# First modulation by feature halves: one half as matrix columns, one half accumulated

## The chip, the cores and the metric

The kernel runs on one core of a Trainium2 chip. The metric is the device time of one execution in microseconds (us); lower is better. Engines are TensorE (PE, with PEld for its weight loads), VectorE (DVE), ScalarE (ACT), GpSimd (POOL) and SyncE (SP); SP, ACT and POOL also issue DMAs, each on a queue of its own.

## The reference, cut to what matters

A two-layer transformer stage (four mixers and two feed-forward blocks over 256 tokens of 1024 features). Only its start is touched: the modulation of the first layer norm's output and the input product of the first mixer (multi-head latent attention). In short:

```
m     = silu(c) @ mod_w[0] + mod_b[0]        # c: 1024 values, mod_w[0]: 1024 x 6144
shift = m[0:1024];  scale = m[1024:2048]     # the first 2048 columns: "group 0"
h     = x * (1 + scale) + shift              # 256 tokens x 1024 features
proj  = h @ w_in                             # w_in: 1024 x 576 = q rank 256 | kv rank 256 | rope 64
c_q   = rms_norm(proj[:, :256]);  c_kv = rms_norm(proj[:, 256:512])
q     = c_q @ w_uq  ...                      # and so on through the mixer
```

All arithmetic is in float32; products are made from high and low parts (float32r) of both operands.

## The kernel before, in words

Everything is written out by hand, one program for each engine; semaphores order them. Each engine runs its program strictly in order, and so does each DMA queue's issuer.

**Weights.** `weight_stream` lists the weights as chunks (256 columns, for the input product); each chunk is two *units* of up to 1024 elements per partition. SP loads a chunk into one of three `raw` slots once the slot's last low parts are written (`w_lo_ready`). ACT's `ahead` rounds a unit to its high part (L1054), VectorE's `ahead` subtracts to get the low part (L1549), and TensorE multiplies three times (high by high, low by high, high by low: L528 to L530). There are six unit buffers. The input product of the first mixer has chunks `("mla_in", 0..2)` for q, kv and rope columns; each has two units, rows 0 to 511 and 512 to 1023 of the weights.

**Modulations.** `modulation_stream` lists 88 chunks of 128 rows of the modulation matrices in groups of eight; VectorE's `modulate` (L1563) multiplies a chunk by the values of silu(c) for its 128 rows (L1576) or multiplies and accumulates (L1579) into `modsum`, over 128 partitions. TensorE's `fold` (L587) turns the sums by sixteen transposes (L600), VectorE reduces them (L1597), adds the bias and makes coefficients. Group 0 (chunks 0 to 7, 128 x 2048, 1 MB each) is the shift and scale above. Chunks 0 and 1 are loaded by POOL (`modulation`, L463), 2 to 5 by SP into the `raw` slots and `vv`, 6 and 7 by POOL; chunk 8 starts group 1, which POOL issues after the bias expansion (L478) that waits for ACT's `bias_row` (L1288).

**The start, engine by engine.** SP (L414): c, identity, positions, constants, buckets, chunks 2 to 5, x, some small loads, then the weights, the first three each after a chunk has been summed out of its slot. TensorE (L773): turns c, turns the parameters (L782), turns x (L789, sixteen transposes), the bias product (L795), `fold(0)`, then the chunks of `mla_in`. ACT (L1255): silu(c), seventeen parameter DMAs (L1276), copies of parameters and of x, `bias_row`, six units of weights, then the high parts of h (L1064) one 128-feature row tile at a time. VectorE (L1897): the eight accumulations with the rotary angles (L1885) between them, the fold's reductions, coefficients, unit 0's low part, then for eight row tiles h (L1625) and its low part (L1632).

**After it.** Squares of q and kv ranks (L1299) are summed by TensorE (L812), rooted on ACT (L1306), inverted on VectorE (L1929), scaled (L1932) and split (L1310, L1937); then TensorE starts the product `uq` (L839) and the mixer goes on. In VectorE's order chunk 8 is summed between the input products, chunk 9 after the split at L1937.

Of the kernel before, what the change touches and what calls it, by code (L numbers as in the profile page):

```python
# [16 lines left out]
P = 128  # L17
D = 1024
KT = D // P
# [94 lines left out]
def weight_stream(w):  # L114
# [66 lines left out]
def modulation_stream(w):  # L181
# [16 lines left out]
    for g in range(len(groups)):  # L198
        rows(g, groups[g])
    return out  # L200


def build(nc, w, consts, out):
# [5 lines left out]
    mods = modulation_stream(w)  # L209
# [8 lines left out]
    for n, (key, parts, _) in enumerate(chunks):  # L218
        count[n % RAW] += 16 * {"uq": 2, "wax": 1}.get(key[0], len(parts))
        landed.append(count[n % RAW])  # L220


    early = range(MODRAW, MODRAW + RAW + 1)
# [9 lines left out]
    with ExitStack() as ctx:  # L233
# [80 lines left out]
        mod_width = [max(sum(src.shape[1] for src, _ in parts) for h, _, parts in mods if h == g) for g in range(NG)]  # L314
# [49 lines left out]
        def unit_ap(ring, u):  # L364
            n = u // 2
            half_len = length[n] // 2
            return ring[:, (u % UNITS) * UL:(u % UNITS) * UL + half_len]
# [9 lines left out]
        def raw_unit(u):  # L377
            n = u // 2
            half_len = length[n] // 2
            return raw[:, n % RAW, (u % 2) * half_len:(u % 2 + 1) * half_len]  # L380
# [25 lines left out]

        def early_slot(n):
            return raw[:, n - MODRAW, :] if n < MODRAW + RAW else vv[:, 0:2048]
# [5 lines left out]
        def _(sp):  # L414
            for i, name in enumerate(("c", "c_2")):
                sp.dma_start(prow[8 * i:8 * i + 8, 0:P],
                             w[name].rearrange("a (n q) -> (a n) q", q=P)).then_inc(sem("c_in"), 16)
            sp.dma_start(cst[:, C_ID:C_ID + P], consts[:, C_ID:C_ID + P]).then_inc(sem("ident_in"), 16)
            sp.dma_start(pos_i, w["positions"].broadcast_to([P, S])).then_inc(sem("pos_in"), 16)
            sp.dma_start(posq_i[:, :], w["positions"][0].rearrange("(t p) -> p t", p=P), allow_slow_non_contiguous=True).then_inc(sem("pos_in"), 16)  # L420
            sp.dma_start(cst[:, P:C_BUCKET], consts[:, P:C_BUCKET]).then_inc(sem("const_in"), 16)
            sp.dma_start(prob[0:BUCKETS + 1, 0:2 * S],
                         consts[0:BUCKETS + 1, C_BUCKET:C_END]).then_inc(sem("buckets_in"), 16)
            for n in early:
                sp.dma_start(early_slot(n), mods[n][2][0][0]).then_inc(sem(f"mod_early{n}"), 16)
            sp.dma_start(x[:, :].rearrange("p (t f) -> p t f", t=2),
                         w["x"][0].rearrange("(t p) f -> p t f", p=P)).then_inc(sem("x_in"), 16)
            sp.dma_start(sinks[:, :], w["attn_sinks_2"].broadcast_to([P, 8])).then_inc(sem("attn_in"), 16)
            for i in range(2):
                sp.dma_start(bf[8 * i:8 * i + 8, :], w["attn_b_f_2"].rearrange("a b -> b a"), allow_slow_non_contiguous=True).then_inc(  # L430
                    sem("attn_in"), 16)
            for n, (key, parts, width) in enumerate(chunks):
                if n < RAW:
                    sp.wait_ge(sem("mod_summed"), early[n] + 1)
                else:
                    sp.wait_ge(sem("w_lo_ready"), 2 * (n - RAW) + 2)
                dst = raw[:, n % RAW, 0:length[n]].rearrange("p (k c) -> p k c", c=width)
                rows = row_tiles[n] // 2
                for i, (src, at) in enumerate(parts):
                    if key[0] == "uq":  # L440
                        to = dst[:, i // 2, at:at + 4 * src.shape[3]].rearrange("p (h c) -> p h c", h=4)
                        sp.dma_start(to, src[:, 0]).then_inc(sem(f"w_in{n % RAW}_{i // 2}"), 16)
                    elif key[0] == "wax":
                        sp.dma_start(dst[:, i * rows:(i + 1) * rows, :], src).then_inc(sem(f"w_in{n % RAW}_{i}"), 16)
                    else:
                        for j in range(2):
                            sp.dma_start(dst[:, j * rows:(j + 1) * rows, at:at + src.shape[2]],
                                         src[:, j * rows:(j + 1) * rows]).then_inc(sem(f"w_in{n % RAW}_{j}"), 16)
            for t in range(2):
# [10 lines left out]
        def _(pool):  # L460
            pool.memset(ones[:, :], 1.0).then_inc(sem("ones"), 1)

            def modulation(a, b):  # L463
                for n in range(a, b):
                    slot = mod_slot[n]
                    if n > MODRAW:
                        last = n - MODRAW if n - MODRAW not in early else slot
                        pool.wait_ge(sem("mod_summed"), last + 1)
# [50 lines left out]
        def _(pe):  # L519
# [256 lines left out]
            pe.wait_ge(sem("const_in"), 16)  # L776
            pe.wait_ge(sem("buckets_in"), 16)
            pe.wait_ge(sem("ones"), 2)
# [5 lines left out]
            ins.then_inc(sem("params_turned"), 1)  # L784
            pe.wait_ge(sem("x_in"), 16)
            for m in range(KT):
                for t in range(2):
# [3 lines left out]
                ins.then_inc(sem("x_turned"), 1)  # L791

            pe.wait_ge(sem("c_act"), 1)
            pe.wait_ge(sem("relb_in"), 16)
            pe.matmul(bank[3][0:8, :], relb[:, :], prob[0:BUCKETS + 1, 0:2 * S], start=True,  # L795
                      stop=True).then_inc(sem("bias_turned"), 1)
            pe.wait_ge(sem("cols_ready"), 5)
            fold(0, (2, 0))


            for j in range(2):
                columns_chunk(("mla_in", j), bank[j], (h_hi, h_lo), e=None if j else 0)
            pe.wait_ge(sem("fold_summed"), 4)
            pe.wait_ge(sem("bias_row"), 1)
            for j in range(2):
                if j:
                    columns_chunk(("mla_in", 2), bank[2], (h_hi, h_lo), 64)
# [6 lines left out]
                ins.then_inc(sem("c_summed"), 1)  # L814
            pe.wait_ge(sem("kr_copied"), 1)
# [228 lines left out]
        def _(act):  # L1044
# [210 lines left out]
            act.wait_ge(sem("c_turned"), 1)  # L1255
            act.activation(c_act, bank[3][:, 0:16], ACT.Silu).then_inc(sem("c_act"), 1)

# [8 lines left out]
            for b, rows in enumerate(PB):  # L1266
                at = 0
                for name, n in rows:
# [9 lines left out]
                    at += n  # L1278
            act.wait_ge(sem("params_turned"), 1)
# [10 lines left out]
            ahead(AHEAD)  # L1290
            for m in range(KT):
                act.wait_ge(sem("h_full"), m + 1)
                h_high(0, m, qz)
# [3 lines left out]
            for j in range(2):  # L1297
                product("mla_in", j)
# [233 lines left out]
        def _(dve):  # L1532
# [30 lines left out]
            def modulate(count):  # L1563

                for n in range(mod_n[0], mod_n[0] + count):
# [5 lines left out]
                    src = early_slot(n) if n in early else modraw[:, slot, 0:width]  # L1571
                    dve.wait_ge(sem(f"mod_early{n}" if n in early else f"mod_in{slot}"), mod_landed[n])
# [326 lines left out]
            dve.wait_ge(sem("c_act"), 1)  # L1899
            modulate(3)  # L1900
            dve.wait_ge(sem("pos_in"), 16 * 2)
            dve.wait_ge(sem("const_in"), 16)
# [316 lines left out]
```

## Time and profile before

| | us |
|---|---|
| median of 3 runs | 961.73 (961.27 to 964.24) |
| profiled execution, whole time | 962.43 |
| profiled execution, span of the trace | 960.6 |
| TensorE busy, share of the span | 847.3 (88%) |
| VectorE busy | 739.9 (77%) |
| ACT busy | 521.8 (54%) |

Busy time is the time in which an engine has an instruction in work. The chain of waits follows, back from the last instruction, what released each step; a number and an engine in such a row tell when the step began and how long it lasted. A stretch has its own limit, so the first 110 us are read by themselves. `x2` behind a row counts instructions; the granted clock of TensorE is a share of its full speed, 0.50 being 1.2 GHz and 1.00 being 2.4 GHz.

### The profile page before, as it was taken

The page shows a single profiled execution, that of the slowest core. Times are in us where ns is not written, and L with a number is a line of the kernel's source. Part 1 is how long each engine was busy: PE and PEld are TensorE (multiplying, and loading weights), DVE is VectorE, ACT ScalarE, POOL GpSimd, SP SyncE. Part 2 cuts the span into 40 slices and gives each one's busy share as a digit, 9 for nine tenths or more (in the row PEclk, how much of TensorE's full clock was granted, in tenths as well). Part 3 has the DMA queues.
Part 4 walks back from the last instruction along what each step waited for, and adds up shares of the span by engine and source line. Part 5 has one row for each costly group of instructions (what it writes and reads, how often), then busy time and mean ns, then how long its engine had stood idle before and what let it go on. Part 6 is the DMA issues. An engine that isn't in the chain of part 4 may idle for free.

```text
span 960.6 us, 14972 instructions
## 1 busy us (share of the span) xinstructions
PE 847.3 (88%) x5749; PEld 779.3 (81%) x5749; DVE 739.9 (77%) x1153; ACT 521.8 (54%) x897; POOL 76.7 (8%) x118
## 2 busy tenths in 40 slices
PE   0487698999999999997999999999798999999946
PEld 0277577999899988996789999999678999789935
DVE  3879777888788778877778888676778857789675
ACT  0355555654444557456474345544465867664962
POOL 1000100001000000023000022010000000000200
PEclk9888899999999999999899999999889999999979
DMA  8877645677979665985746789987354775457411
GB/s 330 294 222 249 233 152 198 213 248 277 335 255 333 247 220 203 379 320 171 287 161 233 270 264 289 278 234 247 132 154 131 227 257 172 136 174 222 154 66 44
DMA packets 122678, 216.31 MB, mean 225 GB/s; under 512 B 12235, under 2 KB 97975, under 8 KB 115440
## 3 DMA queue, kind: packets, MB, share of 16 engines
q1 hardware_dynamic: 106828, 134.79, 42.2%
q0 software_dynamic: 12960, 72.46, 21.9%
q10 hardware_dynamic: 2820, 8.11, 2.4%
q8 instruction: 46, 0.75, 0.3%
q14 instruction: 24, 0.20, 0.1%
HBM read 214.18 MB, written 1.15 MB: 224 GB/s over the span
## 4 chain that ended last, share of the span: by engine, by line
PE 59%; DVE 22%; ACT 9%; issue 6%; DMA 3%; SPq 0%; DVEq 0%; ACTq 0%
PE bank L528 11%; PE bank L529 11%; PE bank L530 11%; PE bank L534 7%; PE bank L535 7%; PE bank L536 7%; DVE w_lo L1549 5%; DVE modsum L1579 3%; DMA raw<-in_mod_w 2%; ACT w_hi L1054 2%; ACT kk L1121 1%; DMA modraw<-in_mod_w 1%; PE bank L654 1%; PE bank L600 1%; DVE kk L2140 1%
## 5 line engine op out<-in xcount | busy, mean ns | idle before, releaser
L528 PE MATMUL bank<-h_hi,w_hi 128*128 128x256 f32 (+2 forms) x1184 | 340.6, 288 | 15.0 <-DVE h_lo L1702 8.6
L1549 DVE TENSOR_TENSOR w_lo<-raw,w_hi 128x1024 fp32r<-128x1024 f32 (+1 forms) x250 | 292.5, 1206 | 75.4 <-ACT w_hi L1054 74.9
L529 PE MATMUL bank<-h_lo,w_hi 128*128 128x256 f32 (+2 forms) x1184 | 336.3, 284 | 0.0
L530 PE MATMUL bank<-h_hi,w_lo 128*128 128x256 f32 (+2 forms) x1184 | 336.1, 284 | 0.0
L1054 ACT ACTIVATE w_hi<-raw 128x1024 fp32r<-128x1024 f32 (+1 forms) x250 | 249.2, 1028 | 80.5 <-PE bank L530 28.8
L528 PEld LDWEIGHTS bank<-h_hi,w_hi 128*128 128x128 f32 (+2 forms) x1184 | 227.4, 192 | 21.1 <-issue 17.8
L529 PEld LDWEIGHTS bank<-h_lo,w_hi 128*128 128x128 f32 (+2 forms) x1184 | 227.3, 192 | 1.3 <-issue 0.5
L530 PEld LDWEIGHTS bank<-h_hi,w_lo 128*128 128x128 f32 (+2 forms) x1184 | 227.2, 192 | 0.2
L534 PE MATMUL bank<-w_hi,o_hi 128*128 128x512 f32 x312 | 126.7, 406 | 18.4 <-DVE o_lo L2083 13.9
L535 PE MATMUL bank<-w_lo,o_hi 128*128 128x512 f32 x312 | 123.2, 395 | 0.0
L536 PE MATMUL bank<-w_hi,o_lo 128*128 128x512 f32 x312 | 123.1, 395 | 0.0
L1579 DVE SCALAR_TENSOR_TENSOR modsum<-modraw,small,modsum 128x2048 f32<-128x2048 f32 (+1 forms) x45 | 90.7, 2016 | 6.0 <-DMA modraw<-in_mod_w 3.0
L534 PEld LDWEIGHTS bank<-w_hi,o_hi 128*128 128x128 f32 x312 | 59.6, 191 | 31.4 <-ACT kk L1511 14.0
L536 PEld LDWEIGHTS bank<-w_hi,o_lo 128*128 128x128 f32 x312 | 59.5, 191 | 13.1
L535 PEld LDWEIGHTS bank<-w_lo,o_hi 128*128 128x128 f32 x312 | 59.7, 191 | 11.9 <-issue 0.7
L470 POOL DMA_DIRECT2D modraw<-in_mod_w x52 | 28.0, 538 | 387.2 <-DVE modsum L1579 136.4
L1245 ACT ACTIVATE kk<-kk 128x512 f32<-128x512 f32 x22 | 13.9, 632 | 71.9 <-DVE kk L1850 71.9
L470 POOL DMA_DIRECT2D modraw<-in_ada_w x32 | 17.5, 547 | 386.3 <-DVE modsum L1579 201.7
L1579 DVE SCALAR_TENSOR_TENSOR of<-modraw,small,of 128x2048 f32<-128x2048 f32 (+1 forms) x21 | 41.9, 1995 | 4.0 <-DMA modraw<-in_mod_w 1.5
L1251 ACT ACTIVATE o_hi<-kk 128x512 fp32r<-128x512 f32 x22 | 13.9, 632 | 45.7 <-DVE kk L1854 45.7
L1240 ACT ACTIVATE kk<-bank,cols 128x256 f32<-128x256 f32 x44 | 22.4, 560 | 28.3 <-PE bank L530 28.0
L1198 ACT ACTIVATE prob<-prob,stat 128x128 f32<-128x128 f32 x32 | 12.8, 401 | 31.6 <-DVE stat L1809 21.4
(274 smaller groups left out, 1157.9 us busy)
## 6 DMA issues: line engine op xcount, KB each, us to landing
raw<-in_ffn_w_in SPq DMA_DIRECT2D x88, 512.0 KB, 6.0
modraw<-in_mod_w POOLq DMA_DIRECT2D x36, 1024.0 KB, 7.0
raw<-in_ffn_w_out SPq DMA_DIRECT2D x44, 512.0 KB, 7.2
modraw<-in_ada_w POOLq DMA_DIRECT2D x16, 1024.0 KB, 5.3
raw<-in_attn_w_in SPq DMA_DIRECT2D x26, 512.0 KB, 5.5
raw<-in_moba_w_in SPq DMA_DIRECT2D x24, 512.0 KB, 8.7
modraw<-in_mod_w POOLq DMA_DIRECT2D x16, 512.0 KB, 4.4
modraw<-in_ada_w POOLq DMA_DIRECT2D x16, 512.0 KB, 5.0
```

What stands on the lines that cost most here:

```text
L470: pool.dma_start(modraw[:, slot, at:at + src.shape[1]], src).then_inc(sem(f"mod_in{slot}"), 16)
L528: pe.matmul(dst, cut(hi(u)), a_hi, start=first, stop=False, skip_group_check=True)
L529: pe.matmul(dst, cut(hi(u)), a_lo, start=False, stop=False, skip_group_check=True)
L530: return pe.matmul(dst, cut(lo(u)), a_hi, start=False, stop=last, skip_group_check=True)
L534: pe.matmul(dst, a_hi, cut(hi(u)), start=first, stop=False, skip_group_check=True)
L535: pe.matmul(dst, a_hi, cut(lo(u)), start=False, stop=False, skip_group_check=True)
L536: return pe.matmul(dst, a_lo, cut(hi(u)), start=False, stop=last, skip_group_check=True)
L1054: act.activation(hi(v), raw_unit(v), ACT.Copy).then_inc(sem("w_hi_ready"), 1)
L1240: act.activation(tiles(conv, s, s + 1), bank[0][:, t * S:(t + 1) * S], ACT.Identity, bias=cb[:, f:f + 1], scale=w2[:, 2 * FT + f:2 * FT + ...
L1245: act.activation(tiles(gated, s, s + 2), tiles(conv, s, s + 2), ACT.Gelu_apprx_tanh).then_inc(sem("ff_gelu"), 1)
L1549: dve.tensor_tensor(lo(v), raw_unit(v), hi(v).bitcast(F32), ALU.subtract).then_inc(sem("w_lo_ready"), 1)
L1579: ins = dve.scalar_tensor_tensor(acc, src, ck, acc, ALU.mult, ALU.add)
```

## The change

Group 0 is cut by features: features 0 to 511 (first half) and 512 to 1023 (second half) of shift and of scale.

- **First half.** Eight new loads F0 to F7 (128 rows by 2 x 512 columns, 0.5 MB each), even ones by SP, odd ones by POOL. TensorE's `first_columns(k)` multiplies each as eight 128x128 stationary blocks by one column of silu(c), so that the sums come out as columns in `bank[2]`, with no accumulation on VectorE and no transposes.
- **Second half.** Eight loads (called E0 to E7 here; chunks 0 to 7 of the list) of the same size, into freed places; VectorE accumulates them at half the former width, with only two of four `fold` parts (eight transposes).
- **Input product.** Units of `mla_in` are now pairs in the order q, kv, rope for the first half of the features, then q, kv, rope for the second (units 0 to 5; a rope unit has 256 elements, the others 1024). TensorE runs units 0 to 2, then the fold of the second half and the bias product, then 3 to 5. VectorE does four row tiles, unit 1, the eight accumulations, unit 2, the reductions, unit 3, four row tiles, units 4 to 8, chunk 8, unit 9.
- **Orders.** SP: c, identity, F0, positions, columns of the constants, F2, x, F4, unit 0, F6, unit 1, E0, E2, E4, E6 (each E after F's place is free), buckets, the rest of the constants, the other weights. POOL: F1, F3, F5, F7, a small load, E1, E3, E5, E7, then as before the bias expansion after `bias_row`, then chunk 8. ACT issues the parameter DMAs before silu(c), and writes `bias_row` after the high parts of h. VectorE does the rotary angles first.

```diff
@@ weight_stream
-    cols(("mla_in", 0), mla_in, 0)
-    cols(("mla_in", 1), mla_in, 256)
-    cols(("mla_in", 2), mla_in, 512, 64)
+    by_row = mla_in.rearrange("(k p) c -> p k c", p=P)
+    q, kv, kr = ([by_row[:, 4 * i:4 * i + 4, a:b] for i in range(2)] for a, b in ((0, 256), (256, 512), (512, 576)))
+    for m, pair in enumerate(((q[0], kv[0]), (kr[0], q[1]), (kv[1], kr[1]))):
+        out.append((("mla_in", m), [(src, 0) for src in pair], 256))
@@ modulation_stream
+    by_half = mod[0].rearrange("(k p) c -> k p c", p=P)[:, :, 0:2048].rearrange("k p (n h c) -> k p n h c", n=2, h=2)
+    for k in range(KT):
+        out.append((0, k, [(by_half[k, :, :, 1], 0)]))
...
+    return out, [by_half[k, :, :, 0] for k in range(KT)]
@@ SP
+            sp.dma_start(cst[:, C_ID:C_ID + P], consts[:, C_ID:C_ID + P]).then_inc(sem("ident_in"), 16)
+            first_modulation(0)
...
+            first_modulation(2)
...
+            first_modulation(4)
+            weights(0, (0,))
+            first_modulation(6)
+            weights(0, (1,))
+            for n in (0, 2, 4, 6):
+                if n:
+                    sp.wait_ge(sem("first_mods"), n - 1)
+                sp.dma_start(row_halves(early_slot(n)), mods[n][2][0][0]).then_inc(sem(f"mod_early{n}"), 16)
...
+            weights(1)
+            sp.wait_ge(sem("mod_summed"), 2)
+            weights(2)
@@ POOL
-            modulation(0, MODRAW)
+            for k in (1, 3, 5, 7):
+                pool.dma_start(row_halves(first_slot(k)), first_half[k]).then_inc(sem(f"first_in{k}"), 16)
             pool.dma_start(relb[0:BUCKETS, :], w["rel_bias_2"]).then_inc(sem("relb_in"), 16)
-            modulation(early[-1] + 1, KT)
+            for n in (1, 3, 5, 7):
+                if n > 1:
+                    pool.wait_ge(sem("first_mods"), n - 1)
+                pool.dma_start(row_halves(early_slot(n)), mods[n][2][0][0]).then_inc(sem(f"mod_early{n}"), 16)
             pool.wait_ge(sem("bias_row"), 1)
@@ TensorE
+            pe.wait_ge(sem("c_act"), 1)
+            def first_columns(k):
+                pe.wait_ge(sem(f"first_in{k}"), 16)
+                for i in range(KT):
+                    ins = pe.matmul(bank[2][:, i:i + 1], first_slot(k)[:, i * P:(i + 1) * P], c_act[:, k:k + 1],
+                                    start=k == 0 and i == 0, stop=k == KT - 1, skip_group_check=True)
+                ins.then_inc(sem("first_mods"), 1)
+            for k in range(4):
+                first_columns(k)
             pe.wait_ge(sem("params_in"), 16 * N_PARAM)
...
+            for k in range(4, 6):
+                first_columns(k)
             pe.wait_ge(sem("x_in"), 16)
...
+            for k in range(6, KT):
+                first_columns(k)
...
+            mla_unit(0, bank[0], 0)
+            mla_unit(1, bank[1], 0)
+            mla_unit(2, bank[2], 0, 64)
+            pe.wait_ge(sem("x_copied"), 4)
+            fold(0, (4, 5), (1, 3))
...
+            pe.matmul(bank[3][0:8, :], relb[:, :], prob[0:BUCKETS + 1, 0:2 * S], start=True,
+                      stop=True).then_inc(sem("bias_turned"), 1)
+            mla_unit(3, bank[0], 1)
+            mla_unit(4, bank[1], 1)
+            pe.wait_ge(sem("bias_row"), 1)
+            rank_sum(0)
+            mla_unit(5, bank[2], 1, 64)
+            rank_sum(1)
@@ ACT
+            ahead(1)
+            for m in range(4):
+                act.wait_ge(sem("h_full"), m + 1)
+                h_high(0, m, qz)
+            ahead(AHEAD)
+            for m in range(4, KT):
+                act.wait_ge(sem("h_full"), m + 1)
+                h_high(0, m, qz)
             act.wait_ge(sem("bias_turned"), 1)
             act.activation(probT[0:8, 0:2 * S], bank[3][0:8, :], ACT.Copy, scale=1 / SCALE["swa"]).then_inc(
                 sem("bias_row"), 1)
@@ VectorE
+            angles(sin, 0.0)
+            angles(cos, 0.25)
+            ahead(0)
...
+            dve.wait_ge(sem("first_mods"), KT)
+            first_coefficients(0)
+            first_rows(0)
+            ahead(1)
+            dve.wait_ge(sem("c_act"), 1)
+            modulate(KT)
+            ahead(2)
...
+            first_coefficients(1)
+            dve.nop().then_inc(sem("coefs"), 1)
+            ahead(3)
+            first_rows(1)
+            ahead(3 + AHEAD)
             modulate(1)
...
+            ahead(4 + AHEAD)
```

## Rows read from the trace of the kernel before

**Rows 1.** Length, then PE, PEld, DVE, ACT, POOL busy us, clock, DMA share, GB/s.
```profile
0.00:49.30 49.30, 10.29 (x40) 7.37 (x41) 29.44 (x41) 10.77 (x20) 4.96 (x13) 0.90 0.86 304
49.30:64.30 15.00, 13.58 (x97) 13.42 (x98) 11.72 (x21) 6.79 (x10) 0.53 (x1) 0.87 0.61 173
```

**Rows 2.** Chain of waits in order of time, 0 to 110: start us, us, what.
```profile
4.37 18.94 DMA raw<-in_mod_w
41.13 3.85 PE bank L600 x16
46.47 1.23 DVE w_lo L1549
49.32 0.55 PE bank L528
66.84 1.76 DVE rstd L1929
75.52 0.58 PE bank L528
```

**Rows 3.** VectorE in order of time: start us, us, line, operation, out<-in, count.
```profile
36.17 4.81 DVE L1579 SCALAR_TENSOR_TENSOR modsum<-modraw,small,modsum 128x2048 f32<-128x2048 f32 x2
47.61 0.73 DVE L1625 TENSOR_SCALAR kk<-qz,lncol 128x256 f32<-128x256 f32 x2
50.90 0.42 DVE L1632 TENSOR_TENSOR h_lo<-kk,h_hi 128x256 fp32r<-128x256 f32 x1
60.79 1.28 DVE L1576 TENSOR_SCALAR modsum<-modraw,small 128x2048 f32<-128x2048 f32 x1
```

**Rows 4.** Busy time by stretch again, 0 to 20 us, for the last column.
```profile
0.00:10.00 10.00, 0.28 (x1) 0.18 (x1) 1.41 (x3) 1.47 (x2) 2.75 (x9) 1.00 0.69 226
10.00:20.00 10.00, 0.00 (x0) 0.00 (x0) 4.20 (x2) 0.00 (x0) 0.53 (x1) 1.00 1.03 402
```

**Rows 5.** DMA from 31.5 to 37; then queues (q1 SP, q0 POOL, q10 ACT), 18.1 to 23.4.
```profile
DMA packets 2330, 1.87 MB, mean 339 GB/s; under 512 B 652, under 2 KB 2330, under 8 KB 2330
...
q1 hardware_dynamic: 160, 1.18, 54.1%
q0 software_dynamic: 134, 0.97, 44.3%
q10 hardware_dynamic: 123, 0.04, 3.4%
```

**Rows 6.** TensorE in order of time; the first is a weight load.
```profile
4.14 0.18 PEld L775 LDWEIGHTS bank<-cst,kk 16*128 16x128 f32 x1 [4.14 <-DMA cst<-in_constants]
4.14 0.28 PE L775 MATMUL bank<-cst,kk 16*128 16x16 f32 x1 [4.14 <-DMA cst<-in_constants]
31.53 3.67 PE L789 MATMUL bank<-cst,x 128*128 128x128 f32 x16 [1.16 <-DMA x<-in_x]
161.31 1.18 PE L639 MATMUL bank<-cst,x 128*128 128x128 f32 x8
```

**Rows 7.** TensorE by stretch: busy us, granted clock, DMA share, GB/s; the last has all engines.
```profile
39.00:40.00 1.00, 0.00 (x0) 0.78 0.43 45
...
53.00:54.00 1.00, 1.00 (x9) 0.93 (x7) 0.68 (x3) 0.71 (x2) 0.00 (x0) 0.90 0.00 0
```

**Rows 8.** ACT in order of time; ACTq is a DMA issue.
```profile
0.75 1.28 ACT L1256 ACT_TABLE_LOAD   x1 [0.75 <-PEq L2206]
4.46 0.18 ACT L1256 ACTIVATE small<-bank 128x16 f32<-128x16 f32 x1 [2.43 <-PE bank L775]
11.44 0.37 ACTq L1276 DMA_DIRECT2D kk<-in_ffn_conv_b  x1
```

**Rows 9.** POOL in order of time; DMA issues, KB, median us to landing; landings of `in_mod_w` to 60.
```profile
38.81 0.55 POOL L470 DMA_DIRECT2D modraw<-in_mod_w  x1 [0.66 <-DVE modsum L1579]
...
modraw<-in_mod_w POOLq DMA_DIRECT2D x12, 1024.0 KB, 6.7
...
DMA to landing us min/median/max: 5.5/9.9/23.5
```

More of the change, by code:

```diff
@@ L218, in build @@
     for n, (key, parts, _) in enumerate(chunks):
-        count[n % RAW] += 16 * {"uq": 2, "wax": 1}.get(key[0], len(parts))
+        count[n % RAW] += 16 * {"uq": 2, "wax": 1, "mla_in": 1}.get(key[0], len(parts))
         landed.append(count[n % RAW])
-    early = range(MODRAW, MODRAW + RAW + 1)
+    early = range(KT)
     mod_slot = [n % MODRAW for n in range(len(mods))]
@@ L414, in _, with weights @@
         def _(sp):
[L415 to L436, printed above, removed]
+            def weights(n, halves=range(2)):
+                key, parts, width = chunks[n]
+                if key[0] in paired:
+                    for i in halves:
+                        src = parts[i][0]
+                        dst = raw_unit(2 * n + i).rearrange("p (k c) -> p k c", c=src.shape[2])
+                        sp.dma_start(dst, src).then_inc(sem(f"w_in{n % RAW}_{i}"), 16)
+                    return
                 dst = raw[:, n % RAW, 0:length[n]].rearrange("p (k c) -> p k c", c=width)
@@ L449, in _ @@
+            for n in range(RAW, len(chunks)):
+                sp.wait_ge(sem("w_lo_ready"), 2 * (n - RAW) + 2)
+                weights(n)
             for t in range(2):
@@ L465, in modulation @@
                     slot = mod_slot[n]
-                    if n > MODRAW:
-                        last = n - MODRAW if n - MODRAW not in early else slot
-                        pool.wait_ge(sem("mod_summed"), last + 1)
+                    pool.wait_ge(sem("mod_summed"), {KT: 4, KT + 1: 6}.get(n, n - MODRAW + 1))
                     for src, at in mods[n][2]:
@@ L791, in _, with mla_unit, rank_sum @@
                 ins.then_inc(sem("x_turned"), 1)
[L793 to L807, printed above, removed]
+            for k in range(6, KT):
+                first_columns(k)
+            def mla_unit(u, dst, i, width=256):
+                step = min(width, P)
+                start_unit(u)
+                for k in range(4):
+                    kt = 4 * i + k
+                    pe.wait_ge(sem("h_ready"), kt + 1)
+                    for f in range(width // step):
+                        at = k * width + f * step
+                        ins = feature_product(dst[0:step, f * S:(f + 1) * S], u, lambda r: r[:, at:at + step],
+                                              tiles(h_hi, kt, kt + 1), tiles(h_lo, kt, kt + 1), kt == 0 and f == 0,
+                                              kt == KT - 1)
+                ins.then_inc(sem("w_used"), 1)
+            def rank_sum(j):
                 pe.wait_ge(sem("c_squared"), j + 1)
@@ L1253, in ffn @@
                 ahead(last_unit[2 * l + 1] + TAIL)
-            act.wait_ge(sem("c_turned"), 1)
-            act.activation(c_act, bank[3][:, 0:16], ACT.Silu).then_inc(sem("c_act"), 1)
             srcs = {
@@ L1278, in _ @@
                     at += n
+            act.wait_ge(sem("c_turned"), 1)
+            act.activation(c_act, bank[3][:, 0:16], ACT.Silu).then_inc(sem("c_act"), 1)
             act.wait_ge(sem("params_turned"), 1)
@@ L1289, in _ @@
                 sem("bias_row"), 1)
[L1290 to L1293, printed above, removed]
             gate_bias(0)
             for j in range(2):
-                product("mla_in", j)
+                ahead(3 + j + AHEAD)
+                act.wait_ge(sem("w_used"), 4 + j)
                 act.activation(tiles(kk, 2 * j, 2 * j + 2), bank[j][:, :], ACT.Square).then_inc(sem("c_squared"), 1)
```

104 lines of the change are left out of this document (68 added, 36 removed).

## The prediction

> **What bounds the kernel now.** I read the busy time by stretch first [rows 1]. Up to 49.3 us TensorE has 10.29 us of work in 49.30; it is nearly full for the next 15 us. The chain of waits in order of time says who it waits for [rows 2]: the DMA of modulation chunks until 23.39, then VectorE's accumulation, which ends at 40.98 [rows 3], then the sixteen fold transposes (41.13 to 44.98), the reductions, the weight split at 46.47, and the first product at 49.32. TensorE's input products end near 64.3; from the first reciprocal (66.84) the normalization leads to the query-rank product `uq` at 75.52. From there on the diff leaves the order of every engine as it is, with VectorE at the same place (next is chunk 9). So the price of the whole change is the shift of that one instant, and I carry its shift unreduced to the end. The profiled execution took 962.43 us, 0.70 over the median of the runs; I set the shift against that execution and apply it to the median, 961.73.
>
> **Step 1, when the first half's data land.** The eight F chunks are 0.52 MB each. Ahead of and including F4 the SP queue carries c, ident, F0, positions, columns, F2, x and F4: 2.8 MB. By then POOL's queue has moved F1, F3, F5, F7, E1 and E3, 3.1 MB, and ACT's the parameters, 0.25: 6.2 MB. Up to F6 it is 7.8 MB (W0's first unit and F6 on SP, E5 on POOL). The kernel before moved 2.26 MB in its first 10 us and then 402 GB/s with rows of 8 KB [rows 4]; with packets of 1 KB and less it was 339 [rows 5]. The new rows are 2 KB, which the trace does not show; I take 370, an estimate between those ends. That puts F4's last byte at 20.6 and F6's at 25.0. The same count for x before (10.4 MB, so 30.3) stands against 31.53 in the trace [rows 6], so 1.2 us go to landing: F4 at 21.9, F6 at 26.2. That the queues share by packet rows 5 show: 134, 160 and 123 packets in one stretch, with 0.97, 1.18 and 0.04 MB.
>
> **Step 2, the columns.** ACT's 17 parameter issues now stand ahead of the Silu. They took from 4.47 to 11.81; moved to 0.75 they end at 8.1, and with a table load of 1.28 and 0.18 for the Silu [rows 8] the activated c is there at 9.6 instead of 4.64. This costs nothing while F4 lands at 21.9: the cover is the loading of F0 to F3, and without it the cost would be at most those 5 us. Each chunk adds eight matmuls of 128x128 weights by one column. The trace has none. The nearest row has the same weight load with 128 columns: sixteen transposes of x in 3.67 us, 0.214 each, and eight later ones in 1.18, about 0.12 each [rows 6]. A lone small matmul is 0.28 after a load of 0.18 [rows 6], so 0.46 if nothing overlaps. Ends 0.11 and 0.46; I take 0.214 and then 0.117, since the load is the same as the transposes'. No gain is hidden there: the columns are new work on TensorE. In the old input product, which starts at 49.32 [rows 2], the granted clock rose from 1.2 to 2.4 GHz at about 53.2 (a mean of 0.90 over the 54th us) [rows 7], after 4 us of work. From 21.9 TensorE has 16 columns, 16 transposes of x and 16 columns to do: 20 at 0.214 and 28 at 0.117 give 29.5. The transposes end at 27.6. Behind them, in ACT's order, stand a copy of x (0.9 to its end), then the first weight rounding (1.03, the mean on the page): 29.5. VectorE's low part of unit 0 (1.23) [rows 2] ends at 30.8, later than the columns. Three coefficient instructions of 0.2 and the lead from the first row to the first product, 47.61 to 49.32 [rows 3], end at 33.1. **First product 33.1, against 49.32.** Ends: 31.0 (columns at 0.11, data 2 us sooner) and 34.6.
>
> The clock could stay low. In the trace it fell to 1.2 GHz inside the 40th us (mean 0.78) [rows 7], while TensorE waited for the accumulation, and the new columns also come in bursts with DMA waits between them. By the Trainium skill, "TensorE: Matmul & The Clock Gate", section "HAM oscillation — how this bites in real kernels", bursts of matmuls with a DMA wait after each run at the low clock every time, which speaks against this change. Told in rows alone: 48 instructions at 0.214 from 21.9 end at 32.2, the first product is at 34.6, and the sum below grows by 1.5 us.
>
> **Step 3, the second half waits for VectorE.** The first product is no longer the end of the modulation. VectorE finishes four rows 2.0 us after it (50.90 plus 0.42, against 49.32) [rows 3] and splits unit 1 (1.23). Only then come the eight accumulations of the E chunks, half as wide: 0.75 for the first (half of the 1.28 in rows 3, plus a gap) and seven at 1.34 (1.23 as a two-input instruction of 1024 elements [rows 2], with the 0.11 that a pair of 2.35 shows in 4.81 [rows 3]): 10.1. **They end 13.4 us after the first product, at 46.5**; the full-width sum ended at 40.98. The saving of half the width (some 8.7 us of VectorE) is spent by starting at 36.3, where the old sum had one and a half chunks to come. The E data do not hold it: another 2.6 MB after 25.0, and 0.5 for unit 1, land by 34.6.
>
> From there, call it M: unit 2's low part (0.43), since unit 2's product stands ahead of the fold in TensorE's order; its twelve matmuls, at 1.2 GHz (0.214 each, as in rows 6) after 6 us of idling, 2.6; eight fold transposes and their end 1.9 (half of 41.13 to 44.98); a reduction 0.85; coefficients 0.65; unit 3's low part 1.23. The second four rows start at M+7.7, and the second products at M+9.4.
>
> **Step 4, the queue behind the bias row.** POOL issues chunk 8 after the bias expansion, which waits for ACT's bias row. Before, chunk 8 went out at 38.81 [rows 9], 22 us ahead of its use at 60.79 [rows 3]. Now ACT writes that row after its eighth high part: three rows at 0.74, a full row and a rounding (3.3 in all) from M+7.7 are M+11.0, the row 0.7, the expansion's issue 0.6 (a POOL issue is 0.55 in rows 9) and gaps: chunk 8 is issued at M+12.5. Landings of POOL's 1 MB chunks took 5.5 us at the least, and the median of the twelve up to 110 us is 6.7 [rows 9]; 6.2, between them, gives M+18.7. VectorE, in order, waits there with the normalization behind it: the sum of chunk 8 (1.28) ends at M+20.0 and unit 9's low part at M+21.2. The root of the query rank would have been ready at about M+19, by 48 products after M+9.4, a square, a table load and a root. From the first reciprocal to `uq` the trace takes 66.84 to 75.52, 8.7, of which 1.2 is unit 9's split [rows 2], now earlier: 7.5. **`uq` starts at M+28.7 = 75.2**, against 75.52: a gain of 0.3 us. So 16 us won at the first product are given back: 13.4 to VectorE's sum, the rest to the second fold and the late chunk 8.
>
> The two-part split of the input product itself removes nothing: 120 matmuls stay 120. The later constants and bucket loads are hidden (needed after M, landed near 36).
>
> **The rivals.** *F data sooner.* If E3 and E5 do not get ahead of F4 and F6, 1 MB less is 2.8 us at 370 GB/s; for it speaks that positions, before F2, were slow only beside POOL's 8 KB rows; against it, that POOL has no reason to wait. With chunk 8 landing in 5.5 us the shift is -3.8: **957.9**. *The low clock throughout* (above): +1.5 less 0.3, **962.9**; the low stretch between the two of rows 7 bears it out in part. *Chunk 8 lands late*: while units 10 and 11 and chunk 9 are loading; under load the early chunks took 9.9 us (median) [rows 9], 3.7 more, so +3.4: **965.1**. It decides by 0.3% from a landing of 9.4. *TensorE becomes the bound*: with no overlap of load and column, 0.46 each, counted from 9.7, TensorE ends its columns at 43.1 and the first product is at 45.4: +12, **973.7**. It costs from 0.19 us a column and is slower by 0.3% from 0.29. For it: the lone 0.28; against it: the transposes overlap at 0.214.
>
> **How the numbers follow.** No change, by the sum: 0.32; low clock 0.18; F data sooner 0.27; chunk 8 late 0.10; columns 0.13. Changes under 0.3% (2.9 us) could not be told from none. Faster 0.27, same 0.50, slower 0.23. The likeliest is 961.4. Its own range, by the ends of steps 2 and 4, is 958.6 to 963.4; to leave out only the column case and the far end of the faster one, 957.5 to 966.5.
>
> **What would show it.** First product near 33; last E accumulation some 13 us later; an idle of VectorE ended by the DMA of chunk 8 before the first reciprocal; `uq` near 75. Column matmuls spaced over 0.29, a first product before 31, or no idle at chunk 8 would prove me wrong at that step.

## The result and the profile after

The changed kernel takes 972.7 us (median; 971.55 to 974.35) where the kernel before took 961.5 in the runs beside it: a ratio of 1.0122, interval [1.0096, 1.0147], so it is slower by 1.2%, or 11 us. The forecast was 961.4 with a range of 957.5 to 966.5; the time lies outside it, beside the fourth rival ("TensorE becomes the bound", 973.7). The profiled execution took 974.35, with a span of 972.5 against 960.6.

The chain of waits from 0 to 110 us, as in [rows 2] (start us, us, what):

```profile
9.43 1.28 ACT L1346
10.96 13.81 PE bank L819 x64
24.78 0.92 PE bank L828 x5
25.70 6.68 PE bank L819 x32
32.38 3.52 PE bank L837 x16
35.90 6.63 PE bank L819 x32
...
70.25 8.30 DMA modraw<-in_mod_w
78.57 1.29 DVE modsum L1651
...
80.99 1.67 DVE rstd L2026
...
88.52 0.58 PE bank L566
```

In [rows 2] the chain began with a DMA of 18.94 us and the accumulation behind it. Now TensorE itself is the chain from 10.96 to 42.5: the new columns (L819), the parameter transposes between them (L828) and the transposes of x (L837). The late chunk 8 stands in it at 70.25, and `uq` starts at 88.52 instead of 75.52, 13.0 us later.

Busy time by stretch, as in [rows 1] (length, then PE, PEld, DVE, ACT, POOL busy us, granted clock, DMA share, GB/s):

```profile
0.00:44.90 44.90, 31.84 (x150) 31.65 (x150) 9.56 (x29) 7.67 (x15) 6.93 (x14) 1.00 0.78 271
44.90:58.50 13.60, 7.56 (x48) 7.38 (x48) 12.53 (x15) 3.82 (x6) 0.00 (x0) 0.88 0.43 107
```

Ahead of the first product TensorE had 10.29 us of work in 49.3; now it has 31.84 in 44.9, and VectorE, which had 29.44, has 9.56. The accumulation of the first half really left VectorE (that of the second half moved behind the first product). On TensorE it came back as 27.5 us of columns, 21.6 more work in all, since the fold and the bias product moved behind as well.

TensorE in order of time, to compare with [rows 6], and then the column line by itself (duration of one in ns: least, median, most; first and last start):

```profile
10.96 13.81 PE L819 MATMUL bank<-small,modraw 128*128 128x1 f32 x64 [6.94 <-ACT small L1346]
25.49 6.89 PE L819 MATMUL bank<-small,vv 128*128 128x1 f32 x32
32.24 3.65 PE L837 MATMUL bank<-cst,x 128*128 128x128 f32 x16
35.69 6.83 PE L819 MATMUL bank<-small,of 128*128 128x1 f32 x32
```

```profile
L819 PEld LDWEIGHTS bank<-small,modraw x64: 288/333/333, 11.0 to 24.4; 128*128 128x128 f32 x64
L819 PE MATMUL bank<-small,modraw x64: 352/352/372, 11.0 to 24.4; 128*128 128x1 f32 x64
```

The code issues 64 column matmuls; the trace has 64 + 32 + 32 = **128**, each with a weight load of its own. Every one of them comes twice. The distance from one to the next is 13.81 / 64 = 0.216 us, so a column costs 0.431, not 0.117 to 0.214, and a chunk 3.45. The sixteen transposes of x, also with 128x128 weights, come once each. And only the first burst has idle time before it, ended by ACT's activated c: no burst waits for data.

VectorE, as in [rows 3], then TensorE's first product behind the sum, then POOL, as in [rows 9] (order of time):

```profile
50.28 5.45 DVE L1654 SCALAR_TENSOR_TENSOR modsum<-modraw,small,modsum 128x1024 f32<-128x1024 f32 x4
55.83 2.67 DVE L1654 SCALAR_TENSOR_TENSOR modsum<-vv,small,modsum 128x1024 f32<-128x1024 f32 x2
58.42 0.42 DVE L1622 TENSOR_TENSOR w_lo<-raw,w_hi 128x256 fp32r<-128x256 f32 x1
78.57 1.29 DVE L1651 TENSOR_SCALAR modsum<-modraw,small 128x2048 f32<-128x2048 f32 x1 [4.84 <-DMA modraw<-in_mod_w]
```

```profile
58.94 0.45 PE L566 MATMUL bank<-h_hi,w_hi 128*64 128x256 f32 x1 [6.43 <-issue]
```

```profile
69.64 0.62 POOL L516 DMA_DIRECT2D ebias<-probT  x1 [36.23 <-ACT probT L1364]
70.25 1.11 POOL L504 DMA_DIRECT2D modraw<-in_mod_w  x2
```

The second half's sum ends at 58.50, M in the prediction's terms. The profile names no releaser for TensorE's 6.43 us of idle time, but unit 2's low part stands behind that sum in VectorE's order and ends at 58.84, 0.10 ahead of TensorE's next product. POOL waits 36.23 us for ACT's bias row, issues chunks 8 and 9 at 70.25, and VectorE stands idle for chunk 8 for 4.84 us before the first reciprocal.

### The profile page after: what moved, and what is told of

Its sections match the earlier page's. It is cut to its first block, busy times and chain, and to the rows that moved or that the text cites. A ratio compares the mean times of both kernels' runs of the same rounds, so it can differ in the third digit from the quotient of the medians.

```text
span 972.5 us, 15225 instructions
## 1 busy us (share of the span) xinstructions
PE 873.2 (90%) x5869; PEld 806.3 (83%) x5869; DVE 731.5 (75%) x1154; ACT 521.6 (54%) x897; POOL 80.2 (8%) x122
## 4 chain that ended last, share of the span: by engine, by line
PE 62%; DVE 20%; ACT 10%; issue 6%; DMA 1%; ACTq 1%; DVEq 0%; POOL 0%
PE bank L566 11%; PE bank L568 10%; PE bank L567 10%; PE bank L572 7%; PE bank L573 7%; PE bank L574 7%; DVE w_lo L1622 4%; PE bank L819 3%; DVE modsum L1654 2%; ACT w_hi L1123 2%; ACT kk L1190 1%; PE bank L692 1%; PE bank L722 1%; DVE kk L2238 1%; ACT prob L1269 1%
## 5 line engine op out<-in xcount | busy, mean ns | idle before, releaser
L1622 DVE TENSOR_TENSOR w_lo<-raw,w_hi 128x1024 fp32r<-128x1024 f32 x250 | 292.6, 1206 | 87.9 <-ACT w_hi L1123 87.5
L1123 ACT ACTIVATE w_hi<-raw 128x1024 fp32r<-128x1024 f32 x250 | 249.8, 1028 | 87.0 <-PE bank L568 31.2
L573 PEld LDWEIGHTS bank<-w_lo,o_hi 128*128 128x128 f32 x312 | 59.8, 192 | 11.9 <-issue 0.7
L504 POOL DMA_DIRECT2D modraw<-in_mod_w x48 | 25.6, 533 | 356.5 <-DVE of L1654 124.4
L1267 ACT ACTIVATE prob<-prob,stat 128x128 f32<-128x128 f32 x32 | 12.8, 401 | 30.9 <-DVE stat L1884 21.6
```

The lines of the kernel that those rows point to most:

```text
L504: pool.dma_start(modraw[:, slot, at:at + src.shape[1]], src).then_inc(sem(f"mod_in{slot}"), 16)
L573: pe.matmul(dst, a_hi, cut(lo(u)), start=False, stop=False, skip_group_check=True)
L1123: act.activation(hi(v), raw_unit(v), ACT.Copy).then_inc(sem("w_hi_ready"), 1)
L1622: dve.tensor_tensor(lo(v), raw_unit(v), hi(v).bitcast(F32), ALU.subtract).then_inc(sem("w_lo_ready"), 1)
```

## The experiments

**Half of the columns.** Only four of the eight column blocks of each chunk are multiplied (the sums of the scale are left out).

```diff
-                for i in range(KT):
+                for i in range(KT // 2):
                     ins = pe.matmul(bank[2][:, i:i + 1], first_slot(k)[:, i * P:(i + 1) * P], c_act[:, k:k + 1],
...
```

> Of the eight column blocks of each first-half chunk only four are multiplied; the scale's coefficients are then made from the shift's sums (their own sums are left out). Theory 1 (TensorE's column matmuls, 0.43 us each as two passes of 0.2156, are the bound up to the first product): 32 matmuls less are 13.8 us less, first product at 31.1 instead of 44.95, total about 960 us, level with the kernel before. Rival (the first half's data): TensorE would wait for DMAs instead, first product stays above 40. Rival (the second half's accumulation and its data set the end whatever the first half does): the total falls by less than 5 us.

Measured: 965.95 against 961.48 beside it (ratio 1.0054, [1.0031, 1.0077]). TensorE in order of time:

```profile
10.68 3.58 PE L819 MATMUL bank<-small,modraw 128*128 128x1 f32 x16 [6.75 <-ACT small L1346]
17.02 3.57 PE L819 MATMUL bank<-small,modraw 128*128 128x1 f32 x16 [2.77 <-DMA modraw<-in_mod_w]
```

The distance stays at 0.22, with half as many. Now TensorE waits for chunks (2.77 here, 0.67 later), which gives back part of the 13.8 us of work taken away: the first product comes at 34.92, 10.0 sooner than in the changed kernel, and `uq` at 78.91, 9.6 sooner. So the number of columns makes the larger part of the loss. The time expected, 960, was missed: besides those waits VectorE still idles 4.68 us for chunk 8.

**Raising the clock first.** Sixteen matmuls of ones, whose product nothing uses, stand ahead of the columns.

```diff
+            for _ in range(16):
+                pe.matmul(bank[0][:, 0:P], ones[:, :], ones[:, :], start=True, stop=True, skip_group_check=True)
             pe.wait_ge(sem("c_act"), 1)
```

> Sixteen matmuls of ones by ones (128x128 by 128 columns) run on TensorE between the turned c and the activated c, about 7 us, so that the clock is up when the columns begin; all else as in the changed kernel. Theory 1a (columns do not hold the clock): passes start near 0.11 us apart and fall back to 0.2156 within some 4 us; 2 to 4 us won, total about 970. Rival (the clock only had to be raised once): all 128 passes at about 0.11, first product near 31, total about 960.

Measured: 974.1 against 961.48 (1.0126), as the changed kernel itself; first product 44.10, `uq` 88.63. TensorE by stretch (length, PE busy us, granted clock, DMA share, GB/s):

```profile
3.90:10.30 6.40, 6.40 (x33) 1.00 0.86 301
10.70:12.75 2.05, 2.02 (x18) 1.00 1.07 365
12.76:16.00 3.24, 3.12 (x16) 0.50 1.05 371
16.90:24.00 7.10, 7.06 (x33) 0.50 1.05 381
```

Here a pass is one of the two records of a column. The first eighteen passes took 2.02 us, 0.112 each. Then, inside an unbroken burst, the granted clock fell to 0.50. From 16.9 to 24.0 it was still 0.50 with TensorE busy for 7.06 of 7.10 us and 32 passes in 6.98, 0.22 each, and it stayed there to the end of the columns. So the clock fell under the columns without any wait in them. Starting them at the high clock won 0.85 us at the first product and nothing at `uq`; 2 to 4 us had been expected. What the columns would cost if they kept the high clock, this run does not show.

**Weights half as wide.** Each column matmul loads 64 weight columns in place of 128; the coefficients of the first half leave its products out.

```diff
-                    ins = pe.matmul(bank[2][:, i:i + 1], first_slot(k)[:, i * P:(i + 1) * P], c_act[:, k:k + 1],
+                    ins = pe.matmul(bank[2][0:64, i:i + 1], first_slot(k)[:, i * P:i * P + 64], c_act[:, k:k + 1],
...
```

> Each column matmul loads 64 weight columns instead of 128; the results are not used (the first half's coefficients are made from the bias alone). Theory 1b (a pass costs its weight load): passes 0.107 us apart instead of 0.2156, columns end about 13.8 us sooner, total about 960. Rival (a fixed price for each matmul): spacing stays at 0.2156, total stays near 973.

Measured in a single run: 962.9 against 961.48, too few to compare the time closely; first product 34.54, `uq` 78.44. TensorE in order of time:

```profile
11.21 3.57 PE L819 MATMUL bank<-small,modraw 128*64 128x1 f32 x32 [7.33 <-ACT small L1346]
25.79 3.67 PE L837 MATMUL bank<-cst,x 128*128 128x128 f32 x16
29.39 2.37 PE L819 MATMUL bank<-small,of 128*64 128x1 f32 x32
```

Still two records for each matmul, but 0.11 a pass where it was 0.216, at the same low clock (the transposes of x take 3.67, as in [rows 6]). The price of such a pass goes with the columns of its weights; the lone column that is multiplied costs nothing that can be seen. In the last burst 32 passes took 2.37 us in place of 3.57, so there the clock rose, which it did not in the changed kernel.

**Operands exchanged.** The activated c is the stationary operand, one column wide, and the chunk moves past it in two pieces of 512; eight small transposes turn the resulting row into columns. All of the computation is there.

```diff
-                for i in range(KT):
-                    ins = pe.matmul(bank[2][:, i:i + 1], first_slot(k)[:, i * P:(i + 1) * P], c_act[:, k:k + 1],
+                for i in range(2):
+                    ins = pe.matmul(bank[2 + i][0:1, :], c_act[:, k:k + 1], first_slot(k)[:, 512 * i:512 * i + 512],
...
+            pe.wait_ge(sem("first_row"), 2)
+            for i in range(KT):
+                ins = pe.transpose(bank[2][:, i:i + 1], kk[0:1, i * P:(i + 1) * P], cst[0:1, C_ID:C_ID + 1])
...
```

> The first half's product with the operands exchanged: the column of silu(c) is the stationary operand (128x1), the chunk moves as two blocks of 512 columns, the sums come out as a row of 1024, which is copied (VectorE and ACT, 512 each) and turned by eight small transposes. Theory 1 (the price is a full weight load for a single moving column): two matmuls of two passes a chunk, 1.7 us at 1.2 GHz or 0.85 at 2.4, instead of 3.45; TensorE then waits for data, first product near 32, total about 960.5. Rival (a product on TensorE in fp32 costs as much in either form): first product above 40.

Measured: 963.86 against 960.79 (1.0022, [1.0009, 1.0034]). TensorE's first chunk (length, PE busy us, granted clock, DMA share, GB/s), TensorE in order of time, then VectorE:

```profile
10.60:13.96 3.36, 3.36 (x4) 1.00 1.06 365
```

```profile
16.97 3.60 PE L819 MATMUL bank<-modraw,small 128*1 128x512 f32 x8 [1.11 <-DMA modraw<-in_mod_w]
24.60 1.97 PE L837 MATMUL bank<-cst,x 128*128 128x128 f32 x16
```

```profile
68.30 1.28 DVE L1657 TENSOR_SCALAR modsum<-modraw,small 128x2048 f32<-128x2048 f32 x1 [5.42 <-DMA modraw<-in_mod_w]
```

Again two records for each matmul (eight for the four of two chunks), now 0.44 apart: 1.8 us for a chunk. The transposes of x take 1.97 us where they took 3.67 in [rows 6], so here the clock was up, although TensorE waited for a DMA between bursts. But the first chunk, ahead of any change of the clock in this trace, took 3.36 us, as long as a chunk of columns (3.45), and at the high clock sixteen column passes of 0.112 would take 1.8 as well. So the exchange did not make the product cheaper at either clock, and its prices are twice those expected (1.7 us at 1.2 GHz, 0.85 at 2.4); what it changed is that the clock rose. The first product comes at 33.95, close to what the prediction forecast (33.1), and `uq` at 78.32. Of the 11.2 us that the change lost, this takes back 8.1. What is left, 3 us, is put down to chunk 8, for which VectorE still idles 5.42; the chain of this run also passes through the query weights, which land at 72.47. The run with both repairs tests it.

**Chunks 8 and 9 issued ahead of the bias row.** The changed kernel, with POOL's wait moved.

```diff
+            modulation(KT, KT + 2)
             pool.wait_ge(sem("bias_row"), 1)
...
-            modulation(KT, 4 * KT)
+            modulation(KT + 2, 4 * KT)
```

> POOL issues chunks 8 and 9 before it waits for the bias row instead of after; nothing else is changed. VectorE's wait of 4.84 us for chunk 8's DMA goes. Theory: the root of the query rank (ready at 77.9, reciprocal at 80.91 in the changed kernel) is next, so 3.0 us are won, total about 969.7. Rival (the wait was covered): total stays at 972.7. Rival (the whole wait counts): 967.9.

Measured: 969.81 against 960.79 (1.0077, [1.0056, 1.0098]). In order of time, the first reciprocal on VectorE:

```profile
77.26 1.75 DVE L2027 RECIPROCAL rstd<-rstd 128x256 f32<-128x256 f32 x1 [1.77 <-ACT rstd L1380]
```

The idle at chunk 8 is gone; VectorE now waits for ACT's root, and `uq` comes at 84.81, 3.7 sooner. The queue behind the bias row is a second loss, at its own place.

**Both repairs together.** The last two edits in one kernel, nothing else.

> The changed kernel with two edits at once: the operands of the first modulations exchanged (the activated c as the stationary column, the chunk moving in two pieces of 512), and chunks 8 and 9 issued ahead of the wait for the bias row. All of the computation is there. Theory 1 (the column matmuls and the late chunk 8 are separate losses, at separate places, and nothing else of weight was mis-sized): the exchange alone put the query-rank product at 78.3 us and the early issue alone was worth 3.7, so it should stand at 74.6 to 75.0, VectorE should wait for ACT's root and not for chunk 8, and the time is 960.0 to 961.0: level with the kernel before, as my forecast had it with a first product at 33. Rival (with the first product 11 us sooner chunk 8 lands under other loads even when issued early, or VectorE's halved sum of the second half is itself the bound): 962.5 or more, with the same idle at chunk 8 or a second product later than 56.5.

Measured: 960.03 against 960.76 (0.9992, [0.9978, 1.0005]): no difference that can be told. The first product is at 34.09, and the reciprocal again waits for the root. VectorE in order of time, then `uq` in the chain of waits:

```profile
66.95 1.75 DVE L2035 RECIPROCAL rstd<-rstd 128x256 f32<-128x256 f32 x1 [1.35 <-ACT rstd L1386]
```

```profile
74.50 0.58 PE bank L567
```

With both losses mended the change is worth about nothing, although its first product stands 15 us before that of the kernel before. The two accounts add up at `uq`: alone the exchange took back 10.2 us there and the early issue 3.7, and both together 14.0. In the medians, each against its own runs of the kernel before, it is 8.1 and 2.2 against 11.9, which is as close as times and `uq` agree (1.8 us, below).

**Both halves at the same time.** The kernel before, with 1 MB chunks: TensorE multiplies the first half of each as rows (c stationary) while VectorE accumulates the second half of the same chunk; then the input product, whole, as before. All of the computation is there. The loading order stays, but that x goes ahead of the last chunk of SP.

```diff
+            def first_rows(k):
+                pe.wait_ge(sem(f"mod_early{k}" if k in early else f"mod_in{mod_slot[k]}"), mod_landed[k])
+                for i in range(2):
+                    ins = pe.matmul(bank[2 + i][0:1, :], c_act[:, k:k + 1], chunk0(k)[:, D * i:D * i + 512],
+                                    start=k == 0, stop=k == KT - 1, skip_group_check=True)
+                ins.then_inc(sem("first_mods"), 1)
...
+                    if g == 0:
+                        acc, src = of_half(modsum[:, :], 1), of_half(chunk0(n), 1)
```

> The kernel before, changed so that both halves of the first modulations are made at the same time from the same 1 MB chunks: TensorE multiplies one half with the activated c as the stationary column, VectorE accumulates the other half as each chunk lands, and only then comes the input product, whole, as before. All of the computation is there. Theory 1 (the second half waited because its sum began only after the first four rows; half the width was worth the 8.7 us that step 3 gave it): VectorE's sum ends about 1.4 us after the last chunk, TensorE's rows 1.8 us after it; with that chunk landing at 32 to 35 the first product is at 39 to 42.5 against 49.3, nothing behind it changes, and the query-rank product stands 7 to 10 us sooner: 951.5 to 955. Rival (what follows the first product is bound by something else that does not move: the first weight units, chunk 8, the bias row): the first product gains as much but the query-rank product stays within 2 us of 75.5, and the time is 959 to 962.

Measured: 959.43 against 960.76 (0.998, [0.9967, 0.9992]), `uq` at 73.09. The time is in the rival's range, but not for its reason: the first product did not gain as both theories had it, and came at 46.39, not at 39 to 42.5. From the chain:

```profile
37.13 1.30 DVE modsum L1611
38.56 1.06 PE bank L611 x8
...
41.78 3.45 ACT w_hi L1081 x5
45.23 0.50 ACT h_hi L1091
```

VectorE's sum ended at 38.4, since its second set of angles stood ahead of the last two chunks. Then five weight roundings on ACT (41.78 to 45.23) stood ahead of the first high part of h; in the kernel before they had been hidden, since that part came later.

**The same, reordered.** VectorE makes both sets of angles earlier; unit 0 is rounded and split before the fold; the other roundings stand behind the first high parts.

```diff
             modulate(1)
             angles(sin, 0.0)
-            modulate(2)
+            modulate(1)
             angles(cos, 0.25)
-            modulate(2)
+            modulate(3)
+            ahead(0)
...
```

> The kernel of e7_both_halves_together with its instructions in another order, and no others: ScalarE rounds weight unit 0 before it copies its part of the row, units 1 and 2 around the high parts of h, and the rest behind them (in e7 five roundings stood ahead of the first high part, 41.7 to 45.1); VectorE makes both sets of angles while it waits for chunks, and splits unit 0 ahead of the fold and unit 1 after four rows. All of the computation is there. Theory 1 (what kept e7's first product at 46.4 is these orders: 3.5 us of roundings, 1.2 of the split, 1.5 of angles): the first product is at 40.5 to 42, the query-rank product at 67 to 69, against 73.1 and 75.5, and the time 953.5 to 956. Rival (the loading of the weights is next: ACT already waited 5 us for the key-value weights in e7's chain): the first product moves as much, the query-rank product stays at 71 or later with ACT idle on the landing of those weights, and the time is 957.5 to 959.5.

Measured: **956.56 against 961.28 (0.9953, [0.9939, 0.9966])**, faster than both kernels. The chain:

```profile
31.53 5.33 PE bank L792 x12
...
46.97 4.50 SPq L451
...
51.51 6.20 DMA raw<-in_mla_w_ukv
...
69.77 0.58 PE bank L539
```

The first product, at 41.51, is where the first theory had it (7.8 sooner than before); `uq`, at 69.77, lies between the two theories (5.8 sooner). The difference stands in the chain: the key-value weights land at 57.7, and ACT, which rounds weights and copies results in one order, had waited 6.3 us in one piece for the query weights ahead of them. Ahead of that transfer SP spent 6.37 us on issuing four loads of query weights (45.10 to 51.47, the row of 4.50 is the last of them); the kernel before took 2.10 for the same four. So the next bound is the loading of weights; no run tested it, and why the issues took longer is open.

**One instant carries the price.** The shift of `uq` in the profiled execution against 75.52, and the difference of the medians:

| kernel | `uq` us | time us |
|---|---|---|
| changed | +13.0 | +11.2 |
| half of the columns | +3.4 | +4.5 |
| clock first | +13.1 | +12.6 |
| chunk 8 early | +9.3 | +9.0 |
| operands exchanged | +2.8 | +3.1 |
| weights half as wide (a single run) | +2.9 | +1.4 |
| both repairs | -1.0 | -0.7 |
| both halves at once | -2.4 | -1.3 |
| the same, reordered | -5.8 | -4.7 |

Over 19 us of shift the two agree within 1.8 us. So reading the change at that instant was sound.

## Why the prediction was wrong

The forecast put `uq` at 75.2; it came at 88.52. By the prediction's own steps:

| step | forecast | measured | difference |
|---|---|---|---|
| 2: first product | 33.1 | 44.95 | +11.85 |
| 3: end of the second sum, behind it | 13.4 | 13.55 | +0.15 |
| 4: chunk 8 issued, behind M | 12.5 | 11.75 | -0.75 |
| 4: its landing | 6.2 | 8.30 | +2.1 |
| 4: from there to `uq` | 10.0 | 9.97 | 0.0 |

**The step that failed is step 2, its price of a column.** I took the transposes of x for the nearest row, since they load the same weights, and 0.214 and 0.117 us from them. Measured were 0.431: a matmul of these operands has two passes with a weight load each, where a transpose has one, and all of them ran at the low clock, where I had the high one from the twentieth instruction on. At 0.431 the 64 columns are 27.6 us of TensorE, and with the transposes of x and of the parameters between them they fill it from the activated c to 42.5. My upper end, 0.46, came from a lone matmul without overlap, and it lay near for another reason than the one I gave: load and column do overlap. The rival's condition (slower from 0.29 a column) and its sum (first product 45.4, 973.7) held; its chance of 0.13 was set by the transposes alone.

The trace of before had shown it. Its bias product is one instruction in the code and stands there twice (TensorE in order of time, kernel before):

```profile
35.13 1.51 PE L795 MATMUL bank<-prob,relb 33*8 33x512 f32 x2
```

A row with the same kind of operation (a product of full 32-bit operands) was nearer than one with the same shape of weights. The Trainium skill says as much in "FP8 and Floating Point Precision", section "TensorE Precision Notes": true FP32 takes four passes through the array. The runs agree on the factor: at the high clock the reduced-precision products of 256 columns came 28 in 3.00 us, 0.21 for 512 columns, and in the kernel with the operands exchanged 512 columns of full 32 bits took 0.88. The trace counts two records, so each is worth two.

```profile
49.00:52.00 3.00, 3.00 (x28) 1.00 0.19 21
```

(TensorE by stretch in the changed kernel; it holds input products only.)

Either half of the miss alone would have cost little at the first product. With half of the columns, which is as many passes as step 2 had, at the low clock, the first product came at 34.92; the prediction's low-clock rival had 34.6. With the operands exchanged, where a chunk at the high clock cost 1.8 us, as sixteen column passes of 0.112 would, it came at 33.95; step 2 had 33.1. Only the second pass and the low clock together made TensorE the bound.

**Step 1 was not tested by the time.** The bursts never waited, so the data were there sooner than needed; x, issued at 4.78, took 14.7 us to land (19.5), F4 15.4 from 5.36 (20.8, where I had 21.9), and F6 18.1 from 6.76 (24.9, where I had 26.2). With half the columns and with weights half as wide TensorE did wait for F4, until 22.18 and 22.29, so this step was sound within 1.3 us. ACT's activated c, forecast at 9.6, came at 10.73 to 10.91, since one parameter issue took 1.31. The cover that I named for it, the loading of F0 to F3, nearly held: F2, the third chunk in TensorE's order, landed at 17.0, and TensorE came to it at 17.9, behind two chunks of 3.45 from 10.96. So the later c costs at most 0.9 us here.

**The clock.** I had columns at the high clock from the twentieth instruction on. They stayed at the low one: the transposes of x, after 21 us of unbroken columns, took 3.65 us as in [rows 6]. The rule that I weighed from the Trainium skill, "TensorE: Matmul & The Clock Gate", section "HAM oscillation — how this bites in real kernels", thus gave the right clock for the columns, but its cause, waits for DMA between bursts, was not this one's: these had no wait. The rows with c stationary had one of 1.11 us and ran at the high clock; with waits of 3.04 and 2.77 us (both halves at the same time) the granted clock did fall, and the chunk behind the second wait took 3.13 us in place of 1.8, so there the trace agrees with the rule. TensorE in that run by stretch (length, PE busy us, granted clock, DMA share, GB/s):

```profile
21.40:24.60 3.20, 3.13 (x4) 0.55 1.02 413
26.40:28.25 1.85, 1.77 (x4) 1.00 1.06 420
```

As an estimate from the passes of 0.112, the 128 passes at the high clock would be 14.3 us of TensorE in place of 27.5. Why the clock rose under the rows, and under weights half as wide, but not under the columns, no run shows.

**Step 3 was right.** The second half waits for VectorE, 13.55 us behind the first product, and so a sooner first product is given back in the main. Both repairs together show it whole: first product 34.09, the second sum again 13.55 us behind it, at 47.64, time unchanged.

**Step 4 was right in mechanism and short in one term.** VectorE idles for chunk 8, and issuing it early moved `uq` by 3.7 us. Its landing took 8.3 us, not 6.2: in that stretch DMA was busy for 0.91 of the time, with 311 GB/s (67.4 to 78.6). My rival for it had 9.9.

## What to carry to other kernels

Count the records of a kind of operation against the instructions in the code before its price is taken from the trace; the nearest row is the one with the same operation and precision, and only then the same shape. Read a price together with its clock: here a chunk cost about the same in either form at the same clock, 3.4 us at the low one and 1.8 at the high one. Making the vector the stationary operand still paid in this kernel, since the clock rose under it and not under the columns. When a sum is shared between two engines, let both work on the same chunk as it lands; here the second half, begun only after the first product, gave back nearly all of the 15 us that the first had won with both repairs, and with both halves at once the kernel became faster by 0.5%.

## What the runs showed of the hardware

A 32-bit matmul of 128x128 weights by one column is two passes, each priced by its weight load: 0.216 us for 128 weight columns and 0.11 for 64 at the low clock, 0.112 for 128 at the high one. With one weight column and 512 moving columns a pass took 0.44 at the high clock and 0.84 at the low pace (four in 3.36). TensorE, busy without a gap for 31.5 us with such columns and some transposes, did not leave 1.2 GHz in the changed kernel, as the pace of its last columns shows (32 passes in 6.83 us), and with the clock raised first a granted clock of 1.00 fell to 0.50 within such a burst. In the changed kernel the granted clock reads 1.00 from the start of the trace to 50 us, while the sixteen transposes of x in 3.65 us, where they took 1.97 at the high clock, show the low one: ahead of the first change that a trace records, the column must be read together with the pace of a known instruction.
